# Expert units of a two-block model in products of 512 and 256 columns, their GELU one unit behind

**Profiler page.** One profiled execution on the slowest core, in us unless ns is written; L12 is line 12 of the kernel. 1 busy time (PEld: TensorE's weight loads), 2 busy tenths in 40 slices (PEclk: granted clock), 3 DMA queues, 4 the chain that ended last, 5 costly groups with the idle time before them and its releaser, 6 DMA issues.

```text
span 3563.5 us, 65566 instructions
## 1 busy us (share of the span) xinstructions
PE 3536.2 (99%) x22726; PEld 3255.1 (91%) x22726; DVE 2577.2 (72%) x4719; ACT 1583.9 (44%) x2206; POOL 1010.5 (28%) x430
## 2 busy tenths in 40 slices
PE   9999999999999999999999999999999999999999
PEld 7888888888888889999999999888899999998887
DVE  7968787868783466665379677888753697678887
ACT  3223323223322345456555555344465655554443
POOL 0000000000000000036688886000167787870000
PEclk9999999999999999999999999999999999999999
DMA  7555444554453333664567666777755576667776
GB/s 258 190 160 173 156 148 134 173 180 154 163 165 113 95 101 119 195 221 136 154 202 239 221 220 222 258 252 255 245 166 160 160 245 218 221 226 245 252 255 212
DMA packets 203270, 682.50 MB, mean 192 GB/s; under 512 B 22498, under 2 KB 24674, under 8 KB 193890
## 3 DMA queue, kind: packets, MB, share of 16 engines
q1 hardware_dynamic: 174162, 570.31, 50.0%
q10 hardware_dynamic: 28944, 109.98, 8.9%
HBM read 643.50 MB, written 36.70 MB: 191 GB/s over the span
## 4 chain that ended last, share of the span: by engine, by line
PE 94%; DVE 3%; DMA 2%; issue 1%; ACT 1%; SPq 0%; DVEq 0%; ACTq 0%
PE bank L620 29%; PE bank L621 28%; PE bank L622 28%; PE bank L1263 2%; DMA acts_in<-acts_spill 1%; PE bank L878 1%; DVE low L1845 1%; PE bank L856 1%; PE bank L723 0%; PE bank L728 0%; PE bank L724 0%; PE bank L668 0%; DMA x<-in_x 0%; PE bank L868 0%; PE bank L675 0%
## 5 line engine op out<-in xcount | busy, mean ns | idle before, releaser
L581 POOL TENSOR_TENSOR low<-raw,high 128x1024 fp32r<-128x1024 f32 x426 | 1010.3, 2379 | 2202.4 <-ACT high L1347 1824.0
L1347 ACT ACTIVATE high<-raw 128x1024 fp32r<-128x1024 f32 x1040 | 1092.8, 1056 | 1212.4 <-PE bank L622 866.3
L620 PE MATMUL bank<-h_lo,high 128*128 128x256 f32 (+1 forms) x4080 | 1249.5, 306 | 4.3 <-DVE sb_v L2256 1.6
L621 PE MATMUL bank<-h_hi,high 128*128 128x256 f32 (+1 forms) x4080 | 1246.0, 305 | 0.0
L622 PE MATMUL bank<-h_hi,low 128*128 128x256 f32 (+1 forms) x4080 | 1246.0, 305 | 0.0
L620 PEld LDWEIGHTS bank<-h_lo,high 128*128 128x128 f32 x4080 | 779.7, 191 | 38.8 <-issue 3.1
L621 PEld LDWEIGHTS bank<-h_hi,high 128*128 128x128 f32 x4080 | 779.7, 191 | 32.8 <-issue 0.7
L622 PEld LDWEIGHTS bank<-h_hi,low 128*128 128x128 f32 x4080 | 779.8, 191 | 32.0
L1845 DVE TENSOR_TENSOR low<-raw,high 128x1024 fp32r<-128x1024 f32 x618 | 739.6, 1218 | 22.3 <-ACT high L1347 21.3
L620 PE MATMUL bank<-low,weighed_hi 128*128 128x512 f32 x1024 | 388.9, 380 | 3.2 <-DVE weighed_lo L1845 3.2
L621 PE MATMUL bank<-high,weighed_hi 128*128 128x512 f32 x1024 | 388.1, 379 | 0.0
(11 more groups left out here) (339 smaller groups left out, 4544.2 us busy)
## 6 DMA issues: line engine op xcount, KB each, us to landing
raw<-in_experts SPq DMA_DIRECT2D x512, 512.0 KB, 3.4
raw<-in_w SPq DMA_DIRECT2D x176, 512.0 KB, 4.2
late_raw<-in_mod_late ACTq DMA_DIRECT2D x64, 1024.0 KB, 4.9
acts_spill<-acts_out ACTq DMA_DIRECT2D x128, 256.0 KB, 2.3
acts_in<-acts_spill SPq DMA_DIRECT2D x128, 256.0 KB, 3.5
raw<-in_w_in SPq DMA_DIRECT2D x56, 512.0 KB, 4.3
raw<-in_w SPq DMA_DIRECT2D x64, 384.0 KB, 3.1
raw<-in_w SPq DMA_DIRECT2D x64, 320.0 KB, 3.6
```

The source lines that it names most:

```text
L581: pool.tensor_tensor(low[:, col], raw[:, col], high[:, col].bitcast(f32), ALU.subtract)\
L620: pe.matmul(out, a[0], b[1], start=start, stop=False, **more)
L621: pe.matmul(out, a[0], b[0], start=False, stop=False, **more)
L1347: act.activation(high[:, slot * UNIT:(slot + 1) * UNIT], raw[:, slot * UNIT:(slot + 1) * UNIT], ACT.Copy)\
```

**Timings so far.**

| | before |
|---|---|
| median of 3 runs | 3568.11 us (3564.62 to 3569.31) |
| the profiled execution | 3565.26 us, span 3563.5 us |
| granted TensorE clock, mean | 0.998 of full speed |
| TensorE matmul busy | 3536.2 us, 99% of the span |
| VectorE busy | 2577.2 us, 72% |
| ScalarE busy | 1583.9 us, 44% |
| GpSimd busy | 1010.5 us, 28% |
| chain of waits that ended last | TensorE 94%, VectorE 3%, DMA 2% |

**Computes.**

```python
def peer_ffn(h, w_pq, sub_keys, expert_u, expert_v):
    ...
    best_s, best_pos = lax.top_k(cand_s, K)
    expert_idx = jnp.take_along_axis(cand_i, best_pos, axis=-1)
    gate = jax.nn.softmax(best_s, axis=-1).astype(h.dtype)
    ...
        u = jnp.take(expert_u, ic, axis=0)
        a = jnp.einsum('cd,chkd->chk', hc, u)
        w = gc * jax.nn.gelu(a, approximate=False)
        return jnp.einsum('chk,chkd->cd', w, jnp.take(expert_v, ic, axis=0))
```

**Modification.** The 96 units behind the choice use one product of 512 columns, the weight's high part against both parts of the activations side by side, and one of 256 columns, the weight's low part against the activations' high part. The half bank that holds high*low is copied to SBUF by ScalarE, VectorE adds the other half to it, and ScalarE takes GELU of the sum one unit later. The stores of GELU's results in these units are issued by SyncE, between its loads of weights, and no longer by ScalarE. The spreads stand behind units 1, 2, 4, 5, 7, 8, 10 and 11 of a trip.

```diff
-SPREAD_BEHIND = (1, 2, 3, 4, 6, 7, 8, 9)
+SPREAD_BEHIND = (1, 2, 4, 5, 7, 8, 10, 11)
...
+        hidden_sum = Area(kept_at, 2 * TOK).take("hidden_sum", 2 * TOK, b=2)
...
+        h2_parts = h2_area.take("h2_parts", 2 * KD * TOK, f32r)
+        h2_hi, h2_lo = [h2_parts[:, b * KD * TOK:(b + 1) * KD * TOK].rearrange("p (k t) -> p k t", k=KD) for b in range(2)]
+        h2_both = h2_parts.rearrange("p (b k a t) -> p k b t a", b=2, k=KD, a=2)
...
-                stream(io["experts"], NK, layer * 256)
+                gelu.n = 2 + layer * NK + ROUTING
+                def acts_store(e, pair):
+                    sp.wait_ge(S["gelu_done"], gelu.next(2))
+                    sp.dma_start(acts_dram[pair], acts_out[:, e % 4:e % 4 + 2, :]).then_inc(S[f"spilled{e // 2 % 2}"], 16)
+                stream(io["experts"], ROUTING + 8, layer * 256)
+                with repeat(sp, (NK - ROUTING - 8) // 8, [unit, gelu], {"unit_used": 8, "gelu_done": 8}) as i:
+                    for n in range(8):
+                        issue(io["experts"][i * 8 + (layer * 256 + ROUTING + 8 + n)])
+                        if n % 2:
+                            acts_store(n - 1, i * 4 + (ROUTING // 2 + n // 2))
...
                 for n in range(8):
                     issue(io["experts"][layer * 256 + (NK + n)])
+                    if n % 2:
+                        acts_store(n - 1, PAIRS - 4 + n // 2)
...
+                def hidden_both(e):
+                    wait("hidden_added")
+                    w = take()
+                    bank = ps[e % 2]
+                    for k in range(KD):
+                        tile = slice(k * P, (k + 1) * P)
+                        pe.matmul(bank.rearrange("p (b t a) -> p b t a", b=2, a=2), w[0][:, tile], h2_both[:, k],
+                                  start=(k == 0), stop=(k == KD - 1), skip_group_check=True)
+                        mm = pe.matmul(pairs_of(bank[:, 0:TOK]), w[1][:, tile], in_pairs(h2_hi[:, k, :]), start=False,
+                                       stop=(k == KD - 1), skip_group_check=True)
+                    mm.then_inc(unit_used, 1)
...
+                pe.wait_ge(S["gelu_done"], T["gelu_done"].value(2))
...
                     for e in range(TRIP):
-                        hidden(e)
+                        hidden_both(e)
                         if e in SPREAD_BEHIND:
                             spread(SPREAD_BEHIND.index(e))
...
+                def keep_hidden(j):
+                    wait("unit_used")
+                    act.activation(hidden_sum[:, j % 2, :], ps[j % 2][:, TOK:2 * TOK], ACT.Copy).then_inc(S["hidden_kept"], 1)
+                def held_sum(j):
+                    wait("hidden_added")
+                    if j % 2 == 0:
+                        wait(f"spilled{j // 2 % 2}", 16)
+                    act.activation(by_halves(acts_out[:, j % 4, :]), unpaired(hidden_sum[:, j % 2, :]), ACT.Gelu)
...
                     for j in range(TRIP):
-                        held(j)
-                        if j % 2:
-                            spill(j, i * (TRIP // 2) + (ROUTING // 2 + j // 2))
+                        act.wait_ge(S["gelu_done"], T["gelu_done"].value(0 if j else -1))
+                        keep_hidden(j)
                         if j in SPREAD_BEHIND:
                             g = SPREAD_BEHIND.index(j)
                             keep_spread(g, i * (SPREAD * TRIP_GROUPS) + SPREAD * g)
+                        if j:
+                            held_sum(j - 1)
+                        refill()
+                    held_sum(TRIP - 1)
...
+                def add_hidden(e):
+                    wait("hidden_kept")
+                    kept = hidden_sum[:, e % 2, :]
+                    dve.tensor_tensor(kept, ps[e % 2][:, 0:TOK], kept, ALU.add).then_inc(S["hidden_added"], 1)
...
-                    for g in range(TRIP_GROUPS + 1):
-                        token = i * (SPREAD * TRIP_GROUPS) + SPREAD * g
-                        if g < TRIP_GROUPS:
-                            hot(g, token)
-                        if g:
-                            collect(g - 1, token - SPREAD)
-                        if g < TRIP_GROUPS:
+                    for e in range(TRIP):
+                        if e < 2:
+                            hot(e, token(e))
                             wait("hot_ready")
+                        add_hidden(e)
+                        if e in SPREAD_BEHIND:
+                            g = SPREAD_BEHIND.index(e)
+                            collect(g, token(g))
+                            if g + 2 < TRIP_GROUPS:
+                                hot(g + 2, token(g + 2))
+                                wait("hot_ready")
```

More of the change, by code:

```diff
@@ L207, in two_blocks @@
         arena_at, arena_cols = acts_at + ACTS, NK * TOK
-        assert arena_at + arena_cols <= room, (arena_at + arena_cols - room)
+        kept_at = arena_at + arena_cols
+        assert kept_at + 2 * TOK <= room, (kept_at + 2 * TOK - room)
+        hidden_sum = Area(kept_at, 2 * TOK).take("hidden_sum", 2 * TOK, b=2)
         def arena(first=0):
@@ L309, in two_blocks @@
         row_parts, row_bias, row_roots, row_inverse = [stats[:, 52 + c:52 + c + n] for c, n in ((0, 4), (4, 2), (6, 2), (8, 2))]
-        h2_hi = h2_area.take("h2_hi", KD * TOK, f32r, k=KD)
-        h2_lo = h2_area.take("h2_lo", KD * TOK, f32r, k=KD)
+        h2_parts = h2_area.take("h2_parts", 2 * KD * TOK, f32r)
+        h2_hi, h2_lo = [h2_parts[:, b * KD * TOK:(b + 1) * KD * TOK].rearrange("p (k t) -> p k t", k=KD) for b in range(2)]
+        h2_both = h2_parts.rearrange("p (b k a t) -> p k b t a", b=2, k=KD, a=2)
         hot = Area(0, HOT).take("hot", HOT)
@@ L444, in two_blocks @@
             "spilled0", "spilled1", "acts_back0", "acts_back1",
-            "gelu_done", "weighted", "rows_done", "rows_copied", "row_copied", "rows_flipped",
+            "hidden_kept", "hidden_added", "gelu_done", "weighted", "rows_done", "rows_copied", "row_copied", "rows_flipped",
             "act_step", "dve_step",
@@ L526, in _ @@
             spilled, weighted = [Tally("spilled0"), Tally("spilled1")], Tally("weighted")
+            gelu = Tally("gelu_done")
             for layer in range(LAYERS):
@@ L1274, in _ @@
                     mm.then_inc(S["choice_flipped"], 1)
-                with repeat(pe, TRIPS, all_t, {"unit_used": TRIP, "gelu_done": TRIP, "hot_ready": TRIP_GROUPS,
+                pe.wait_ge(S["gelu_done"], T["gelu_done"].value(2))
+                T["gelu_done"].next(TRIP * TRIPS)
+                with repeat(pe, TRIPS, all_t, {"unit_used": TRIP, "hidden_added": TRIP, "hot_ready": TRIP_GROUPS,
                                                "spread_copied": TRIP_GROUPS}):
                     for e in range(TRIP):
-                        hidden(e)
+                        hidden_both(e)
                         if e in SPREAD_BEHIND:
@@ L1356, in _ @@
             T["spread"].n = 2
+            T["hidden_added"].n = 2
             def square(x, sq, k, cols, first=None):
@@ L1693, in held @@
                     refill()
+                def keep_hidden(j):
+                    wait("unit_used")
+                    act.activation(hidden_sum[:, j % 2, :], ps[j % 2][:, TOK:2 * TOK], ACT.Copy).then_inc(S["hidden_kept"], 1)
+                    T["hidden_kept"].next()
+                def held_sum(j):
+                    wait("hidden_added")
+                    if j % 2 == 0:
+                        wait(f"spilled{j // 2 % 2}", 16)
+                    act.activation(by_halves(acts_out[:, j % 4, :]), unpaired(hidden_sum[:, j % 2, :]), ACT.Gelu)                        .then_inc(S["gelu_done"], 1)
+                    T["gelu_done"].next()
                 def spill(j, pair):
@@ L1726, in _ @@
                 with repeat(act, TRIPS, all_t, {"unit_used": TRIP, "gelu_done": TRIP, "spread": TRIP_GROUPS,
+                                                "hidden_kept": TRIP, "hidden_added": TRIP,
                                                 "spilled0": 4 * TRIP, "spilled1": 4 * TRIP}) as i:
                     for j in range(TRIP):
-                        held(j)
-                        if j % 2:
-                            spill(j, i * (TRIP // 2) + (ROUTING // 2 + j // 2))
+                        act.wait_ge(S["gelu_done"], T["gelu_done"].value(0 if j else -1))
+                        keep_hidden(j)
                         if j in SPREAD_BEHIND:
@@ L2024, in _ @@
             credit = {"mod_added": 2, "product_ready": 2, "residual_added": 2, "gelu_done": 2,
-                      "spread_copied": 2, "spread": 2, "mod_used_dve": JUNK, "late_used": 1}
+                      "spread_copied": 2, "spread": 2, "hidden_added": 2, "mod_used_dve": JUNK, "late_used": 1}
             for c, name in enumerate([name for name, n in credit.items() for _ in range(n)]):
@@ L2541, in collect @@
                     T["spread_copied"].next()
+                def add_hidden(e):
+                    wait("hidden_kept")
```

(20 more changed lines are left out.)

**Estimate beforehand.** The prediction took TensorE to set the time in the 192 expert units. It summed -10 us for products, +6 for waits before the outputs and +8 for late adds to +4 us: 3572 us, range 3560 to 3584 us.

**Effect.** New time over old: 1.0038, so close to no change.

The changed kernel took 3582.35 us in the median against 3568.11 us before; the ratio is 1.0038 (95% interval 1.0028 to 1.0048), 14 us more. One of the changed kernel's seven runs took 9408 us and is left out of the ratio as slow; the other six took 3579.08 to 3583.37 us. The profiled execution took 3582.35 us with a span of 3580.6 us, 17.1 us above the span before.

A forecast was written before the change was run, and what follows sets the result against it.

The forecast's parts named there:

- within 0.2%: Whole kernel: time within 0.2% of before, chance 0.43, against 0.22 for faster and 0.35 for slower by over 0.2%.
- late adds: Start of a trip, two groups prepared between VectorE's adds: an add about half a microsecond late, 8 us likely in all.
- wait at the end: Before each layer's first output product: TensorE stands through copy, add and first weighing, about 3 us a layer, 6 in all.
- saving of the wide product: 192 expert units: one product of 512 columns replaces two of 256, saving 0.053 us a unit, 10 us in all.
- 7 ns in each of 8 steps: Each expert unit: 512 columns take 216 ns against 223 ns for two products of 256, 0.053 us a unit.
- 0.5 to 1 us in each of 16 trips: TensorE's loss to late adds at trip starts, more in the first trip; put at some 10 us at most.
- some 31 us: VectorE's work in a trip of 35 us: each group's passes plus an add of about 0.4 us a unit.
- strongest way to slower: Adds late twice in every trip, behind each pair of spreads: 1.2 us a trip, 19 us in all, ending at 3583 us.
- Slack for the store: Expert units: the store's move to the sync engine, like ScalarE's extra copy, was to fall into slack.

**Why the prediction was right in its mechanism and short in its sum.**

The forecast was 3572 us, within 0.2%, in a range of 3560 to 3584 us. The time was 3582.35 us, inside the range, but slower by 0.38%; "within 0.2%" had been held the likeliest. It stayed inside the range although 6.8 us came from a place that no sum of the forecast had; that is luck, since the upper bound was set for late adds of 19 us, which cost 15.8 us.

**The main cause.** The change put VectorE on TensorE's path: a bank is free only when VectorE has added its halves, and that add stands in one queue with the two passes of 1.22 us that prepare each spread. In the changed kernel TensorE's waits for these adds inside the trips of 12 units were 7.3 and 8.5 us in the two layers, 15.8 us. (The 96 units of a layer, up to the first output product, took 290.63 and 291.81 us; 280.3 us of this are products and spreads and 3.0 us are the wait at the end.) With only the preparation of a trip's first two spreads moved into the trip before, the kernel took 3571.3 us, ratio 1.0013 instead of 1.0038, and from the second trip on a trip took 35.1 instead of 35.8 us in the first layer, 35.2 instead of 35.9 us in the second. In the profiles 5.9 us of the gain lie in these stages and 2.9 us in the output products, which that edit leaves alone. With four spreads and preparations put in a row the waits grew again and the kernel took 3580.3 us, although its wait at the end was gone.

**The saving of the wide product, 10 us: right.** A unit went from 2.68 to 2.62 us, 11 us in 192 units. (The forecast's 7 ns in each of 8 steps make 0.056 us a unit, where it wrote 0.053.) With the wide product alone taken apart the kernel took 3586.7 us, 7 us more by the ratios, so some 40% of the saving comes back as waits for VectorE. By the table in the Trainium skill, page "TensorE: Matmul & The Clock Gate", section "Back-to-back issue gap" (262 cycles for 256 columns, 518 for 512), two products of 256 would cost 2.5 ns more than one of 512, an estimate of 4 us in all. The traces here show 223 ns for two products of 256 and 216 ns for one of 512, a difference of 7 ns; the measurement decides.

**The wait at the end, 6 us: right in size, half right in its cause.** TensorE stood 3.0 us before the first output product of each layer, of which the profile lists 2.85. The forecast put this down to the last spread, which had moved from behind the tenth to behind the twelfth unit. With the last spread alone moved one unit ahead 2.06 us were left, because the last unit's copy and add stand in front of the first weighing in VectorE's order. With the weighing put first as well, 0.3 us were left, and the stages took 284.15 and 284.76 us.

**The late adds, "8 us likely, some 10 us at most": the size that was wrong.** The mechanism and its place, the start of a trip, were as forecast; the size was 15.8 us. The forecast's own "0.5 to 1 us in each of 16 trips" make 8 to 16 us and not 10 at most, and the measured 0.8 to 0.9 us in nearly all trips behind the first lie inside its step; the first trip of each layer lost 1.9 us. It had reckoned with one late add a trip. Each trip has two, and each costs more than the wait listed: 0.29 us in the profile was 0.55 us by the starts of the matmuls, since the first matmul behind a wait also holds up the second. (VectorE's load, put at "some 31 us" of a trip, comes to 30 us by the forecast's own terms.) The "strongest way to slower", two late adds a trip behind each pair of spreads for 19 us and 3583 us in all, came near the time by luck: the late adds stand at one place of the trip and cost 15.8 us, and without the 6.8 us of the outputs the kernel would have ended near 3576 us, an estimate (3582.35 - 6.8).

**What was not in the sum: the output products, 6.8 us.** They took 668.0 instead of 661.2 us, with waits for GELU's results coming back from HBM and at least 3.0 us at half clock, in two stretches of the second layer behind waits of 2.8 and 3.3 us, the first of them the wait at the end itself. The store's move is not their cause: with the store back on ScalarE they took 667.2 us. A part follows from the moved end, by the timelines and not by a run of its own: the third pair of results is weighed 12.6 us behind VectorE's first weighing in both kernels, but that weighing now stands 1.28 us ahead of the first output product and not 2.88 us, and in the first layer TensorE's wait for the pair grew from 0.65 to 2.05 us. Taking the wait at the end away does not bring this lead back: with the weighing put ahead of the last add it was 1.28 us still, and the outputs took 667.1 us. The wait of 3.3 us late in the second layer is for a load that took 9.0 us to land; the other changed kernels show at most 1.6 us there, and what delayed it stays open.

**Slack for the store: right.** With the store back on ScalarE the kernel took 3579.5 us (1.0034) and the stages were the same within 0.1 us. ScalarE's extra copy was not tried by itself.

The sum by the profile: -11.5 us for the products (192 x 0.06), +6.0 at the end of the stages, +15.3 inside the trips (15.8, less the 0.25 us a layer by which the stages before exceeded 96 x 2.68 + 64 x 0.45 us) and +6.8 in the outputs make +16.6 us, where the spans differ by 17.1.

**What to carry to other kernels.**

When an engine that was off the path is given a small task that frees a buffer, look at what stands before that task in its queue: the task costs 0.42 us here, but it waits behind two passes of 1.22 us, and TensorE with it. Average load (VectorE had 74%) did not show this; write the two timelines side by side for the densest stretch and for the joint between two rounds of a loop. And when a producer's last step moves to the end of a stage, follow its whole chain into the next stage, with every other task that stands in the same queue ahead of it and every load that waits behind it.

**What the runs showed of the hardware.**

In these traces a matmul behind a short wait cost more than the wait that is listed: its successor started 0.31 instead of 0.22 us later, so waits of 0.1 to 0.3 us, some of them not listed, cost 0.2 to 0.6 us. And TensorE's granted clock fell to its lower level, 1.2 GHz (0.50 in 3231.5 to 3234.0 us), behind some waits of 2 to 3 us but not behind all: in the changed kernel it stayed at 1.00 (2225 to 2230 us) behind the 2.85 us before the first layer's outputs and fell behind the same wait in the second layer. With the last spread a unit earlier it fell behind 2.06 us (0.50 in 2226 to 2229 us).
